# Two transformer blocks on one core: later transposes at stage boundaries, and the narrow weight blocks moved inside the gated stages

**Profiler page.** The page is one execution under the profiler, slowest core; times in us unless marked ns, Lnnn a source line. Parts: engine busy times, 40 slices in busy tenths (PEclk is TensorE's granted clock), DMA queues, the critical chain, the costliest instruction groups (busy, mean ns, idle before and its releaser), DMA issues.

```text
span 1358.4 us, 16493 instructions
## 1 busy us (share of the span) xinstructions
PE 1294.4 (95%) x6399; PEld 1034.9 (76%) x6399; DVE 784.7 (58%) x1191; ACT 651.4 (48%) x1015; POOL 61.9 (5%) x100
## 2 busy tenths in 40 slices
PE   6999999999899999999999999999799999999997
PEld 5999967667678788888787788887676667888876
DVE  5554443357766755445566765446766657655456
ACT  5444332345555454434465655444465446554434
POOL 2000000112100000000100000002000000000000
PEclk9999999999999999999999999999899989999999
DMA  8645542445334475456554755555562316536532
GB/s 265 195 156 155 171 155 93 144 127 155 89 105 141 155 239 183 143 171 216 167 190 163 231 172 170 188 187 146 173 205 91 124 45 200 184 131 220 193 128 94
DMA packets 112830, 219.42 MB, mean 162 GB/s; under 512 B 7282, under 2 KB 12418, under 8 KB 112624
## 3 DMA queue, kind: packets, MB, share of 16 engines
q1 hardware_dynamic: 111536, 215.67, 48.5%
q0 software_dynamic: 1216, 2.70, 1.3%
HBM read 217.26 MB, written 1.08 MB: 161 GB/s over the span
## 4 chain that ended last, share of the span: by engine, by line
PE 82%; DVE 9%; ACT 4%; issue 3%; DMA 2%; POOL 1%; DVEq 0%; SPq 0%; POOLq 0%; ACTq 0%
PE bank L1531 25%; PE bank L1533 25%; PE bank L1532 25%; PE bank L1542 4%; DVE weights_lo L1801 3%; ACT weights_hi L1642 2%; PE bank L1617 1%; DVE h L1833 1%; DVE row L1819 1%; DVE x_t_lo L1805 1%; DVE temp L1829 1%; DMA weights_raw<-in_ple_w_proj 1%; ACT squares L1661 1%; ACT prob L1712 1%; POOL stats L2169 1%
## 5 line engine op out<-in xcount | busy, mean ns | idle before, releaser
L1801 DVE TENSOR_TENSOR weights_lo<-weights_raw,weights_hi 128x1024 fp32r<-128x1024 f32 (+1 forms) x396 | 471.5, 1197 | 394.2 <-ACT weights_hi L1642 393.3
L1642 ACT ACTIVATE weights_hi<-weights_raw 128x1024 fp32r<-128x1024 f32 (+1 forms) x396 | 407.7, 1036 | 406.6 <-PE bank L1533 362.2
L1531 PE MATMUL bank<-weights_hi,x_t_hi 128*128 128x512 f32 (+3 forms) x968 | 389.9, 403 | 8.4 <-DVE weights_lo L1801 6.5
L1532 PE MATMUL bank<-weights_lo,x_t_hi 128*128 128x512 f32 (+3 forms) x968 | 379.3, 392 | 0.0
L1533 PE MATMUL bank<-weights_hi,x_t_lo 128*128 128x512 f32 (+3 forms) x968 | 379.1, 392 | 0.0
L1531 PEld LDWEIGHTS bank<-weights_hi,x_t_hi 128*128 128x128 f32 (+1 forms) x968 | 182.5, 188 | 57.1 <-DVE weights_lo L1801 10.3
L1533 PEld LDWEIGHTS bank<-weights_hi,x_t_lo 128*128 128x128 f32 (+1 forms) x968 | 181.7, 188 | 42.4 <-issue 0.4
L1532 PEld LDWEIGHTS bank<-weights_lo,x_t_hi 128*128 128x128 f32 (+1 forms) x968 | 182.2, 188 | 36.3 <-issue 0.6
L1531 PE MATMUL bank<-x_t_hi,weights_hi 128*128 128x272 f32 x352 | 102.9, 292 | 2.0 <-DVE x_t_lo L1805 2.0
L1533 PE MATMUL bank<-x_t_hi,weights_lo 128*128 128x272 f32 x352 | 102.9, 292 | 0.0
L1532 PE MATMUL bank<-x_t_lo,weights_hi 128*128 128x272 f32 x352 | 102.3, 291 | 0.0
(11 more groups left out here) (279 smaller groups left out, 1200.5 us busy)
## 6 DMA issues: line engine op xcount, KB each, us to landing
weights_raw<-in_ffn_w_in SPq DMA_DIRECT2D x80, 512.0 KB, 4.2
weights_raw<-in_f_w_up SPq DMA_DIRECT2D x64, 512.0 KB, 3.7
weights_raw<-in_f_w_down SPq DMA_DIRECT2D x64, 512.0 KB, 4.4
weights_raw<-in_ffn_w_out SPq DMA_DIRECT2D x44, 512.0 KB, 4.5
weights_raw<-in_w_in SPq DMA_DIRECT2D x32, 512.0 KB, 3.7
weights_raw<-in_b_w_qkv SPq DMA_DIRECT2D x24, 512.0 KB, 4.2
weights_raw<-in_a_w_in SPq DMA_DIRECT2D x16, 512.0 KB, 5.2
weights_raw<-in_ple_w_gate SPq DMA_DIRECT2D x16, 512.0 KB, 4.4
```

Of the source, the lines that this page charges most:

```text
L1531: pe.matmul(it.to, sh, mh, start=it.first and i == 0, stop=False)
L1532: pe.matmul(it.to, sh, ml, start=False, stop=False)
L1642: act.activation(it.hi, it.source, ACT.Copy).then_inc(signal["split.act"], 1)
L1801: dve.tensor_tensor(it.lo, it.source, it.hi.bitcast(F32), ALU.subtract).then_inc(signal["split.dve"], 1)
```

**Timings so far.**

| what | before |
|---|---|
| median of three runs | 1359.49 us (1357.36 to 1367.52) |
| profiled execution | 1360.13 us, span 1358.4 us |
| mean granted TensorE clock | 0.984 |
| TensorE busy | 1294.4 us (95%) |
| VectorE busy | 784.7 us (58%) |
| ScalarE busy | 651.4 us (48%) |
| chain that ended last | TensorE 82%, VectorE 9%, ScalarE 4%, issue 3%, DMA 2% |
| transfers from HBM | 217.26 MB read, 161 GB/s over the span |

**Computes.**

```python
# first block
h = h + 0.5 * swiglu(rms_norm(h, g1), ffn1_w_in, ffn1_w_out)      # w_in: 1024 x 5632, w_out: 2816 x 1024
h = h + token_mixer(rms_norm(h, g2), ...)
h = h + 0.5 * swiglu(rms_norm(h, g3), ffn2_w_in, ffn2_w_out)
# second block, two layers
for i in range(2):
    m = gmlp(rms_norm(h)) if i == 0 else diff_attention(rms_norm(h))
    h = h + rms_norm(m)
    h = h + rms_norm(square(relu(rms_norm(h) @ w_up)) @ w_down)    # 1024 x 4096, 4096 x 1024
    e = sigmoid(rms_norm(h) @ w_gate + b) * (p[i] @ w_proj)
    h = h + rms_norm(e)
```

**Patch.** Three things change in the order of the program. In the two gated stages the two blocks of 256 columns, which came last, come after the second pair of 512-column blocks. In `pre_norm` the transposes of the halves go from ticks 3 and 4 to 4 and 5 (for tile 1 to 4 and 6), the finding of the scale (and with it `stage_begins`, for the last tile) from 5 to 5 or 6; at the boundary from the first `ple` stage to the attention all of these are one tick later still. The transposes of rotated queries and keys go from 5 to 7. The branch that could put a split on GpSimd is removed; before, `on_pool` was only ever `None` or 0, so no split was placed there.

```diff
     def glu(w_in, w_out, tiles):
         up = []
-        for c in range(0, D_FF, COLS):
+        for c in (0, COLS, D_FF // COLS * COLS, *range(2 * COLS, D_FF // COLS * COLS, COLS)):
             n = min(COLS, D_FF - c)
             up += [Block(w_in, c, n, tiles, ("gate", c // COLS)), Block(w_in, D_FF + c, n, tiles, ("up", c // COLS))]
...
         while len(splits) < min(len(released) + SPLIT_SLOTS, len(stream)):
-            if on_pool[0] == 0 and len(splits) >= begun[0] + 2:
+            if between_stages[0] and len(splits) >= begun[0] + 2:
                 break
             split_next()
 
     def stage_ends():
-        on_pool[0] = 0
+        between_stages[0] = True
 
     def stage_begins():
-        on_pool[0] = None
+        between_stages[0] = False
         advance()
...
-    def pre_norm(t, gain, last):
+    def pre_norm(t, gain, last, late=0):
...
-        defer(lambda: turn_half(0), 3)
-        defer(lambda: turn_half(1), 4)
-        defer(find_scale, 5)
+        defer(lambda: turn_half(0), 4 + late)
+        defer(lambda: turn_half(1), (6 if t == 1 else 5) + late)
+        defer(find_scale, (6 if t == 1 else 5) + late)
...
-    ple(0, lambda t: pre_norm(t, attn_pre, 1))
+    ple(0, lambda t: pre_norm(t, attn_pre, 1, 1))
...
-        defer(turn_it, 5)
+        defer(turn_it, 7)
```

More of the change, by code:

```diff
@@ L197 @@
     "load": (), "gain": (), "fetch": (), "store": (), "region": (),
-    "split": ("act", "dve", "pool"), "product": ("pe",), "turn": ("pe", "act", "dve"), "lift": ("pe", "act"),
+    "split": ("act", "dve"), "product": ("pe",), "turn": ("pe", "act", "dve"), "lift": ("pe", "act"),
     "square": ("act",), "rsqrt": ("dve", "pool"), "rows": ("dve",), "rows_scaled": ("dve",), "gained": ("dve",),
@@ L302, in two_blocks @@
     loads, splits, released = [], [], []
-    begun, on_pool = [0], [None]
-    split_count = Counter()
+    begun, between_stages = [0], [False]
     def load_next():
@@ L309, in load_next @@
         loads.append(add("load", slot=n % RAW_SLOTS, to=raw[:, n % RAW_SLOTS, :, 0:b.n], source=b.source(j),
-                         freed=(splits[n - RAW_SLOTS].mark,) if n >= RAW_SLOTS else ()))
+                         freed=(splits[n - RAW_SLOTS].on("dve"),) if n >= RAW_SLOTS else ()))
     def split_next():
@@ L315, in split_next @@
         slot = n % SPLIT_SLOTS
-        engine = "pool" if on_pool[0] else "dve"
-        split_count[engine] += 1
         splits.append(add("split", source=raw[:, n % RAW_SLOTS, :, 0:b.n], hi=w_hi[:, slot, :, 0:b.n],
-                          lo=w_lo[:, slot, :, 0:b.n], engine=engine, mark=(f"split.{engine}", split_count[engine]),
+                          lo=w_lo[:, slot, :, 0:b.n],
                           freed=released[n - SPLIT_SLOTS] if n >= SPLIT_SLOTS else ()))
-        if on_pool[0]:
-            on_pool[0] -= 1
         if len(loads) < len(stream):
@@ L426, in go @@
             advance()
-            item = add("product", split=splits[b.at + j].mark, bank_freed=freed, first=j == 0, last=j == b.pieces - 1,
+            item = add("product", split=splits[b.at + j].on("dve"), bank_freed=freed, first=j == 0, last=j == b.pieces - 1,
                        to=held[b, t][0:n, 0:b.n],
@@ L466, in products_by_feature @@
                     cols = slice(f * P, (f + 1) * P)
-                    item = add("product", split=splits[b.at + j].mark, bank_freed=freed if j == 0 else (), first=j == 0,
+                    item = add("product", split=splits[b.at + j].on("dve"), bank_freed=freed if j == 0 else (), first=j == 0,
                                last=j == b.pieces - 1, to=bank[:, 0:KEYS],
@@ L1798, in split @@
         def split(it):
-            if it.engine == "dve":
-                on.wait_ge(signal["split.act"], it.n + 1)
-                dve.tensor_tensor(it.lo, it.source, it.hi.bitcast(F32), ALU.subtract).then_inc(signal["split.dve"], 1)
+            on.wait_ge(signal["split.act"], it.n + 1)
+            dve.tensor_tensor(it.lo, it.source, it.hi.bitcast(F32), ALU.subtract).then_inc(signal["split.dve"], 1)
         def turn(it):
@@ L2160, in fetch @@
                 pool.dma_start(it.to, it.source, allow_slow_non_contiguous=it.slow).then_inc(signal[it.key], 16)
[L2162 to L2165, removed]
         def rsqrt(it):
@@ L2186, in normalise @@
             pool.tensor_copy(it.meta, it.meta_prob).then_inc(signal["normalise.pool"], 1)
-        work = {"identity": identity, "masks": masks, "table_ones": table_ones, "fetch": fetch, "split": split, "rsqrt": rsqrt,
+        work = {"identity": identity, "masks": masks, "table_ones": table_ones, "fetch": fetch, "rsqrt": rsqrt,
                 "normalise": normalise,
```

**Forecast.** The prediction took TensorE to bound the kernel nearly everywhere, with savings only where it stands still. Its terms, 11 + 4 - 5 + 1 = 11 us off 1359.5, gave 1348.5 us, between 1339 and 1358.

**Effect.** Change in run time: -0.53%.

The changed kernel takes 1353.80 us (median of 20 runs, 1350.81 to 1356.90) where the kernel before took 1360.33 us in the same series (1357.36 to 1367.60). The ratio is 0.9947 with a 95% interval of 0.9934 to 0.9960: about 7 us faster by the ratio, 6.5 us by the medians. The profiled execution took 1355.34 us, its span is 1353.6 us and its mean granted clock 0.980 (0.984 in the profiled execution before). Over all executions the two kernels do not differ in this: the mean is 0.981 in the 20 of the changed kernel and 0.981 in 29 of the kernel before, taken with the experiments.

What follows compares the result with a forecast made beforehand.

Steps and rivals of the forecast that it cites:

- the three outcomes: Whole kernel: faster by over 1% with a chance of 0.36, within 1% 0.59, slower by over 1% 0.05.
- 4 from the order of the blocks and the queries' transposes: Attention and gated stage's end: covers the 2.6 us wait and most of the 2.8 us one, 4 us more together.
- 2.8 us wait of a transpose for the hidden rows: End of the gated stage: the wider blocks cover most of this 2.8 us wait.
- The queries' transposes two ticks later: At the queries' transposes: the two-tick shift covers the 2.6 us wait there.
- 11 of the 16.5 us as removed: Stage boundaries: of TensorE's ten waits at transposes for the scaled row, 16.5 us, 11 us go.
- 5 us that grow on weights_lo: Stage boundaries: TensorE arrives earlier at the low parts; the 6.8 us wait on weights_lo grows by an estimated 5 us.
- Less idling may return 1 us: Stretch after the long waits, clock 0.91 to 0.92 over 40 us: less idling may return 1 of 3.4 us.
- The splits are held until one or two products later: Seven boundaries: next stage waits 3 us more for weights_lo than the transposes gave back, 1375 us; slower by over 1% 0.05.

**Why the prediction held, and which of its terms did not.**

The time, 1353.8 us, lies in the range of 1339 to 1358 us, and within 1% was the likeliest of the three outcomes. The forecast of 11 us off was too much by 4 to 5 us, and the right total hides terms that were wrong in size and in sign. Of the 11 us, 7 were to come from the later transposes, which alone bring no measurable gain, and 4 from the order of the blocks and the queries' transposes, which alone bring 5.3 and 2.3 us. That the time still fell into the range is in good part luck.

**The main cause of the gain is the order of the blocks.** With that order alone, in the kernel before, it takes 1354.75 us, 5.3 us less (ratio 0.9961, 0.9945 to 0.9976); in the second gated stage alone it brings 3.9 us (ratio 0.9971, 0.9958 to 0.9984). The prediction had the mechanism half right: it saw the 2.8 us wait of a transpose for the hidden rows, and took most of it as gained. It did not see what the wait hung on. The narrow pieces at the end of the stage are used up so quickly that the next stage's loads began only 0.9 us before its first product; ScalarE waited 1.47 and 2.48 us for them and VectorE, in program order, made the hidden rows behind their splits. With wide pieces last, these loads begin 4.8 us ahead of it and the wait is gone. That the loads are the link is read from the two timelines; no run changed the loads alone.

**The queries' transposes two ticks later: right.** The wait was 2.6 us, and that part alone brings 2.3 us (ratio 0.9983, 0.9967 to 0.9999).

**"11 of the 16.5 us as removed", less 5 us that grow on weights_lo, plus 1 us of clock: this is the step that failed.** It made 7 us of the forecast. The later transposes alone take 1362.18 us, a ratio of 1.0012 (0.9993 to 1.0030). The whole 16.5 us of waits for the scaled row went, more than was forecast, but in that kernel the wait on the low part of the weights (`weights_lo`) grew from 6.8 to 20.1 us and the one on the low part of the transposed rows (`x_t_lo`) from 3.7 to 6.4 us, 16.0 us in all and not 5. The three waits together were 27.0 us in 26 stops and became 26.5 us in 15. They end on one chain: VectorE normalises the second tile, scales its row and then makes the low part of the third piece of the next weights. A later transpose lets TensorE reach that split sooner; it does not make the chain shorter. The prediction named this chain, and put too small a price on it.

**"Less idling may return 1 us" of clock: nothing came back in the mean.** The mean granted clock is 0.981 in 20 executions of the changed kernel and 0.981 in 29 of the kernel before; with the later transposes alone it is 0.980. What the change made was not less idling but longer idling in one piece: at the boundary into the first MLP one stop of 2.85 us where stops of 1.18 and 0.48 us and shorter stood before, and behind it a granted clock of 0.54 over 3.7 us where it had been 1.00, which is 1.7 us. The boundary into the second MLP has the same (0.57). This is what "TensorE: Matmul & The Clock Gate" of the Trainium skill describes in the section "HAM oscillation — how this bites in real kernels": waits (for DMA there) between groups of matmuls let the clock fall, and the next group starts at half rate. The trace agrees at this boundary: half a product took 1.34 us in place of 0.70 us behind the stop. At the four boundaries into the MLPs and the ple stages, with the transposes late, the clock fell like this behind all 12 single stops of 2.3 to 2.9 us in three profiled executions; with the transposes at their old ticks, in 5 of 16 cases in four. So a long stop makes the fall likelier, and is no rule: one of 2.84 us in the kernel before was followed by 1.00. A run that splits three pieces ahead between the stages, and changes nothing in TensorE's order, bears this out: the waits on `weights_lo` and `x_t_lo` fall by only 3.5 us in all (27.3 to 23.8), but in 21 stops in place of 13, the longest 3.5 us in place of 6.1; the clock stays at 1.00 at that boundary and its mean is 0.985, and the time is 1347.85 us, a ratio of 0.9902 (0.9877 to 0.9928) against 0.9947.

**"The splits are held until one or two products later" as the way to a slower kernel: wrong in sign for the hold as it stands beside these transposes.** With the hold ended at the old tick, now ahead of the second tile's last transpose, and all else as changed, the kernel takes 1359.76 us, a ratio of 0.9999, and the whole gain is gone. The wait on `x_t_lo` grows from 6.4 to 9.8 us, because splits that are not needed yet stand in VectorE's way, the wait on `weights_lo` falls by 1.5 us, and the mean clock is 0.977 in place of 0.981. So the later end of the hold belongs to the later transposes: if the parts add up, these without it would have been a loss. A longer hold with the transposes at their old ticks was not run.

**What to carry to other kernels.**

Before placing an instruction later on the engine that waits, follow what it waits for to its end: if the next instruction waits on the same chain, the wait only moves. Count the length of the single stops and not only their sum: here the same sum of waits cost more clock in few long stops than in many short ones, though not behind every one of them. And at the end of a stage look at how soon its last buffers come free, since that sets when the next stage's loads start.

**What was not expected of the hardware.**

The clock differs between executions in a stretch where the program is the same. In the attention's second half the kernel before has this (length; busy us and count of PE, PEld, DVE, ACT, POOL; granted clock; DMA share; GB/s):

```profile
1065.00:1080.00 15.00, 13.23 (x62) 9.13 (x60) 7.54 (x22) 6.83 (x22) 0.00 (x0) 1.00 0.32 107
```

With only the order of the blocks changed, far ahead of it, the same part of the program had, in its profiled execution:

```profile
1060.00:1075.00 15.00, 13.32 (x41) 9.18 (x40) 5.74 (x15) 4.71 (x12) 0.00 (x0) 0.61 0.21 73
```

There TensorE works in short groups between stops for the softmax, and this execution lost 4.9 us from the first stretch of the attention to its end against the kernel before, nearly as much as the whole change brings. It took 1359.09 us, the slowest of its 12 runs (median 1354.75 us). The spread of the kernel before goes with the clock too: its slowest of 29 runs, 1368.34 us, has a mean clock of 0.974, its two fastest, 1357.58 us each, 0.985 and 0.982. So differences of this size have to be read from the ratios of many runs, or from a stretch of the trace, and not from the spans of two profiles.
